# Dilated attention: the third pattern accumulated on the second in PSUM, its masks multiplied on Pool

### What does this kernel compute?

```
for window, dilation in ((128, 1), (512, 4), (2048, 16)):
    half = window // (2 * dilation)              # 64
    scores = q . k(p + dilation*j), |j| <= half  # times HEAD_DIM ** -0.5; keys outside are masked
    s = sum(exp(scores - m));  o = sum(exp(scores - m) * v) / s;  lse = m + log(s)
w = softmax(lse over the three patterns)
attn = sum(w * o) * silu(g_a)
mix = concat(attn, fourier branch);  y = x + mix @ w_out
```

### What was edited?

The second and the third pattern now share groups: group 4+r holds residue r of dilation 4 (two blocks) and residues r, r+4, r+8, r+12 of dilation 16 (two blocks), so there are 8 groups instead of 12 and four blocks add up in PSUM in each of the last four. For that the columns of the second pattern stand in the order of the third (`columns`, `queries`), and its queries come from `q16`; `q4` is gone. The third pattern has no mask matmul: Pool multiplies a mask of 0 or 1 into `PT` after the exponential. The values run three steps behind the scores instead of two. All copies of the transposed values (`Vd`) are on VectorE. Ln, Exp and the product with the reciprocal are done in four parts of 512 columns, one after each of four exponentials.

```diff
-N_GROUPS = 12
+N_GROUPS = 8
-    groups = ([(1, [0], 4 * g) for g in range(4)] + [(4, [r], 0) for r in range(4)]
-              + [(16, list(range(4 * g, 4 * g + 4)), 0) for g in range(4)])
-    for g, (d, residues, j0) in enumerate(groups):
+    parts = ([(g, 1, [0], 4 * g) for g in range(4)]
+             + [(4 + r, d, [r] if d == 4 else [r, r + 4, r + 8, r + 12], 0) for r in range(4) for d in (4, 16)])
+    for g, d, residues, j0 in parts:
...
+def columns(t, p):
+    c0, ncol = p["c0"], p["ncol"]
+    if p["d"] == 4:
+        return t[:].rearrange("p (j m) -> p j m", j=4)[:, :, c0 // 4:(c0 + ncol) // 4]
+    return t[:, c0:c0 + ncol]
+def queries(q, q16, p):
+    q0, ncol = p["q0"], p["ncol"]
+    if p["d"] == 1:
+        return q[:, q0:q0 + ncol]
+    if p["d"] == 16:
+        return q16[:, q0:q0 + ncol]
+    r, m0 = q0 // 512, q0 % 512 // 4
+    return q16[:].rearrange("p (j r m) -> p r j m", j=4, r=4)[:, r, :, m0:m0 + ncol // 4]
+THIRD = [b for b in range(N_BLOCKS) if BLOCKS[b]["d"] == 16]
...
         def pool_program(h):
...
-                    if hd >= 1:
-                        h.wait_ge(s_sc, N_BLOCKS * hd - 8)
-                    h.tensor_copy(out=q4[:].rearrange("p (r m) -> p r m", r=4),
-                                  in_=qT[hd % 2][:].rearrange("p (m r) -> p r m", r=4)).then_inc(s_q4, 1)
...
...
+                if hd < 8:
+                    h.wait_ge(d_mk, 16)
+                    for b in THIRD:
+                        n = N_BLOCKS * hd + b
+                        m0 = BLOCKS[b]["mask"]
+                        h.wait_ge(s_pt, n + 1)
+                        h.tensor_tensor(out=PT[n % NP][:], in0=PT[n % NP][:], in1=mk[:, m0:m0 + 512],
+                                        op=ALU.mult).then_inc(s_pm, 1)
...
         def pe_scores(h, hd, b):
...
-            h.matmul(psc[n % 2][:], lhsT=ident[:], rhs=mk[:, block["mask"]:block["mask"] + 512], start=True, stop=False)
+            masked = block["d"] < 16
+            if masked:
+                h.matmul(psc[n % 2][:], lhsT=ident[:], rhs=mk[:, block["mask"]:block["mask"] + 512],
+                         start=True, stop=False)
...
         def pe_values(h, hd, b):
...
+            if block["d"] < 16:
+                h.wait_ge(s_pt, n + 1)
+            else:
+                h.wait_ge(s_pm, 8 * hd + THIRD.index(b) + 1)
...
         def pe_program(h):
...
-                if n >= 2:
-                    pe_values(h, (n - 2) // N_BLOCKS, (n - 2) % N_BLOCKS)
+                if n >= 3:
+                    pe_values(h, (n - 3) // N_BLOCKS, (n - 3) % N_BLOCKS)
...
         def act_program(h):
...
-                    if hd + 1 < 8 and VT_AFTER.get(b, 1) % 2 == 0:
-                        act_vd(h, hd + 1, VT_AFTER[b])
-                if n >= N_BLOCKS + 4 and (n - 4) % N_BLOCKS == 0:
-                    hd = (n - 4) // N_BLOCKS - 1
-                    h.wait_ge(s_aD, 8 * (hd + 1))
-                    h.activation(out=accD[hd % 2][:], in_=accD[hd % 2][:], func=AF.Ln).then_inc(s_lnD, 1)
-                    h.wait_ge(s_lnD, hd + 1)
-                    h.activation(out=accD[hd % 2][:], in_=accD[hd % 2][:], func=AF.Exp, scale=-1.0).then_inc(s_reD, 1)
+                if n >= N_BLOCKS + 4 and (n - 4) % N_BLOCKS < 4:
+                    hd, part = (n - 4) // N_BLOCKS - 1, (n - 4) % N_BLOCKS
+                    cols = slice(512 * part, 512 * part + 512)
+                    h.wait_ge(s_aD, 4 * (hd + 1))
+                    h.activation(out=accD[hd % 2][:, cols], in_=accD[hd % 2][:, cols], func=AF.Ln).then_inc(s_lnD, 1)
+                    h.wait_ge(s_lnD, 4 * hd + part + 1)
+                    h.activation(out=accD[hd % 2][:, cols], in_=accD[hd % 2][:, cols], func=AF.Exp,
+                                 scale=-1.0).then_inc(s_reD, 1)
...
         def dve_group(h, hd, b):
...
+            vN = aN[:].rearrange("p (m j r) -> p r j m", j=4, r=4)[:, r]
+            vD = aD[:].rearrange("p (m j r) -> p r j m", j=4, r=4)[:, r]
+            h.tensor_tensor(out=vN, in0=pnum[bank][:].rearrange("p (j m) -> p j m", j=4), in1=vN,
+                            op=ALU.add).then_inc(s_aN, 1)
+            h.tensor_tensor(out=vD, in0=pden[bank][:].rearrange("p (j m) -> p j m", j=4), in1=vD,
+                            op=ALU.add).then_inc(s_aD, 1)
...
         def dve_program(h):
...
-                if hd + 1 < 8 and VT_AFTER.get(b, 0) % 2 == 1:
+                if hd + 1 < 8 and b in VT_AFTER:
                     dve_vd(h, hd + 1, VT_AFTER[b])
-                if n >= N_BLOCKS + 5 and (n - 5) % N_BLOCKS == 0:
-                    hd = (n - 5) // N_BLOCKS - 1
-                    h.wait_ge(s_reD, hd + 1)
+                if n >= N_BLOCKS + 5 and (n - 5) % N_BLOCKS < 4:
+                    hd, part = (n - 5) // N_BLOCKS - 1, (n - 5) % N_BLOCKS
+                    cols = slice(512 * part, 512 * part + 512)
+                    h.wait_ge(s_reD, 4 * hd + part + 1)
```

More of the change, by code:

```diff
@@ L140 @@
 N_BLOCKS = 24
-N_GROUPS = 12
-MASK_ROW = "LLLLabRRRRLabababR"
+N_GROUPS = 8
+MASK_ROW = "LLLLRRRRLabababR"
+MASK_SECOND = {"LabR": 128 * len(MASK_ROW), "abab": 128 * len(MASK_ROW) + 512}
+MASK_COLS = 128 * len(MASK_ROW) + 1024
 def score_blocks():
     blocks = []
-    groups = ([(1, [0], 4 * g) for g in range(4)] + [(4, [r], 0) for r in range(4)]
-              + [(16, list(range(4 * g, 4 * g + 4)), 0) for g in range(4)])
-    for g, (d, residues, j0) in enumerate(groups):
+    parts = ([(g, 1, [0], 4 * g) for g in range(4)]
+             + [(4 + r, d, [r] if d == 4 else [r, r + 4, r + 8, r + 12], 0) for r in range(4) for d in (4, 16)])
+    for g, d, residues, j0 in parts:
         nq = 16 // d
@@ L168, in score_blocks @@
                     kinds += "".join("L" if i == 0 else "R" if i == nq else "b" if j == i else "a" for j in mine)
-            blocks.append(dict(group=g, d=d, r=residues[0], parity=parity, pieces=pieces,
-                               mask=128 * MASK_ROW.index(kinds)))
-    return blocks
+            blocks.append(dict(group=g, d=d, r=residues[0], pieces=pieces, first=parity == 0 and d < 16,
+                               last=parity == 1 and d != 4,
+                               mask=MASK_SECOND[kinds] if d == 4 else 128 * MASK_ROW.index(kinds)))
+    return blocks
+def columns(t, p):
[11 more added lines that the diff above has]
+    return q16[:].rearrange("p (j r m) -> p r j m", j=4, r=4)[:, r, :, m0:m0 + ncol // 4]
 BLOCKS = score_blocks()
+THIRD = [b for b in range(N_BLOCKS) if BLOCKS[b]["d"] == 16]
 N_VT = 9
@@ L210, in build @@
     rope_d = D("rope", [2, 32, 1024 + NT], F32)
-    masks_d = D("masks", [128, 128 * len(MASK_ROW)], BF16)
+    masks_d = D("masks", [128, MASK_COLS], BF16)
     dft_d = D("dft", [128, 48, 512], BF16)
@@ L298, in build @@
                 gaT = SB(s2, "gaT", [128, NT], BF16)
-                q4 = SB(s2, "q4", [128, NT], BF16)
                 q16 = SB(s2, "q16", [128, NT], BF16)
@@ L303, in build @@
                 accD = SBn(s2, "accD", 2, [128, NT], F32)
-                mk = SB(s2, "mk", [128, 128 * len(MASK_ROW)], BF16)
+                mk = SB(s2, "mk", [128, MASK_COLS], BF16)
                 psc = PSn(s2, "psc", 2, [128, 512], F32)
@@ L366, in build @@
         s_vt = sem("s_vt")
-        s_vdA = sem("s_vdA")
-        s_vdD = sem("s_vdD")
-        s_q4 = sem("s_q4")
+        s_vd = sem("s_vd")
         s_q16 = sem("s_q16")
@@ L372, in build @@
         s_pt = sem("s_pt")
+        s_pm = sem("s_pm")
         s_pv = sem("s_pv")
@@ L675, in pool_program @@
                 if hd >= 1:
-                    h.wait_ge(s_nD, hd)
+                    h.wait_ge(s_nD, 4 * hd)
                     h.wait_ge(d_ga, 16 * hd)
@@ L797, in pe_vtrans @@
             if n >= 2:
[L798 to L802, removed]
+                h.wait_ge(s_vd, n - 1)
             for j, (vi, k0, d) in enumerate(VT_GROUPS[g]):
@@ L815, in pe_scores @@
             if b == 8:
-                h.wait_ge(s_q4, hd + 1)
-            if b == 16:
                 h.wait_ge(s_q16, hd + 1)
@@ L820, in pe_scores @@
                 h.wait_ge(s_pt, n - 1)
-            q = {1: qT[sl], 4: q4, 16: q16}[block["d"]]
-            h.matmul(psc[n % 2][:], lhsT=ident[:], rhs=mk[:, block["mask"]:block["mask"] + 512], start=True, stop=False)
+            masked = block["d"] < 16
+            if masked:
+                h.matmul(psc[n % 2][:], lhsT=ident[:], rhs=mk[:, block["mask"]:block["mask"] + 512],
+                         start=True, stop=False)
             for k, p in enumerate(block["pieces"]):
-                d, k0, q0, c0, ncol = p["d"], p["first_key"], p["q0"], p["c0"], p["ncol"]
+                d, k0 = p["d"], p["first_key"]
                 last = k == len(block["pieces"]) - 1
-                m = h.matmul(psc[n % 2][:, c0:c0 + ncol], lhsT=kT[sl][:, k0:k0 + 127 * d + 1:d],
-                             rhs=q[:, q0:q0 + ncol], start=False, stop=last)
+                m = h.matmul(columns(psc[n % 2], p), lhsT=kT[sl][:, k0:k0 + 127 * d + 1:d],
```

(82 more changed lines are left out.)

### What did one profiled run look like?

The page is one execution under the profiler, slowest core; times in us unless marked ns, Lnnn a source line. Parts: engine busy times, 40 slices in busy tenths (PEclk is TensorE's granted clock), DMA queues, the critical chain, the costliest instruction groups (busy, mean ns, idle before and its releaser), DMA issues.

```text
span 1643.6 us, 25150 instructions; the slowest of 8 cores (1629.0 to 1643.6 us)
## 1 busy us (share of the span) xinstructions
PE 1503.8 (91%) x7954; PEld 749.4 (46%) x8108; DVE 687.3 (42%) x856; ACT 563.7 (34%) x875; POOL 437.1 (27%) x321
## 2 busy tenths in 40 slices
PE   0999799979999999999999999788888889989999
PEld 0344344434444444444445454365666644434444
DVE  3662242450543333333108783057787743312211
ACT  2441442431544444444232223167777710000000
POOL 2230220220226666656303321023332320100000
PEclk9999899999999999999999999989999999999999
DMA  9686475237542332122763322233223669697665
GB/s 208 193 237 179 106 192 164 65 128 191 125 107 62 72 74 74 54 67 70 153 150 93 93 72 71 68 123 139 92 94 126 205 194 190 113 183 163 165 154 145
DMA packets 113820, 211.87 MB, mean 129 GB/s; under 512 B 10336, under 2 KB 77024, under 8 KB 101856
## 3 DMA queue, kind: packets, MB, share of 16 engines
q1 hardware_dynamic: 91536, 167.79, 33.0%
q0 software_dynamic: 22160, 42.47, 16.8%
HBM read 193.97 MB, written 58.72 MB: 154 GB/s over the span
## 4 chain that ended last, share of the span: by engine, by line
PE 71%; DMA 9%; DVE 8%; ACT 5%; issue 4%; POOL 2%; SPq 0%; ACTq 0%; DVEq 0%; POOLq 0%
PE ps_pacc L722 44%; PE ps_py L907 12%; PE ps_po L891 5%; DMA sb_xq<-x_t 3%; DVE sb_sqb L1035 2%; POOL sb_xacc L594 2%; ACT sb_sqb L923 2%; DMA VS<-sb_ot 2%; DMA sb_xr<-x_own 2%; DVE sb_accN L1163 2%; DVE sb_accD L1165 2%; PE ps_pnum L855 1%; PE ps_pvt L804 1%; PE ps_psc L822 1%; PE ps_psc L826 1%
## 5 line engine op out<-in xcount | busy, mean ns | idle before, releaser
L722 PE MATMUL ps_pacc<-sb_hTa,sb_wbf 128*128 128x512 bf16 x3010 | 681.4, 383 | 19.8 <-ACT sb_ot L969 9.4
L722 PEld LDWEIGHTS ps_pacc<-sb_hTa,sb_wbf 128*128 128x128 bf16 x3072 | 302.1, 98 | 390.3 <-issue 36.6
L907 PE MATMUL ps_py<-sb_wo,sb_mixT 128*128 128x512 bf16 x1003 | 221.8, 380 | 8.2 <-DVE sb_yo L1202 5.3
L722 PE MATMUL ps_pacc<-sb_hTb,sb_wbf 128*128 128x512 bf16 x1002 | 223.5, 380 | 1.2
L907 PEld LDWEIGHTS ps_py<-sb_wo,sb_mixT 128*128 128x128 bf16 x1024 | 100.2, 98 | 129.8 <-issue 10.7
L722 PEld LDWEIGHTS ps_pacc<-sb_hTb,sb_wbf 128*128 128x128 bf16 x1024 | 100.4, 98 | 122.5 <-issue 2.6
L594 POOL TENSOR_TENSOR sb_xacc<-sb_xacc,sb_sqb 128x512 f32<-128x512 f32 x70 | 88.6, 1265 | 183.1 <-DVE sb_sqb L1035 183.0
L1007 ACT ACTIVATE sb_PT<-ps_psc 128x512 bf16<-128x512 f32 x192 | 113.7, 603 | 58.1 <-PE ps_psc L826 57.8
L607 POOL TENSOR_TENSOR sb_ot<-sb_t 32x512 bf16<-32x512 f32 x80 | 100.5, 1256 | 112.1 <-DVE sb_t L1129 111.7
L1202 DVE TENSOR_TENSOR sb_yo<-ps_py,sb_xr 128x512 f32<-128x512 f32 x64 | 44.3, 692 | 185.3 <-DMA sb_xr<-x_own 131.1
L969 ACT CAST sb_ot<-ps_pacc 128x512 bf16<-128x512 f32 x80 | 46.4, 583 | 190.8 <-PE ps_pacc L722 158.2
(11 more groups left out here) (87 smaller groups left out, 1545.1 us busy)
## 6 DMA issues: line engine op xcount, KB each, us to landing
sb_xq<-x_t SPq DMA_DIRECT2D x40, 1024.0 KB, 12.8
sb_wbf<-w_in POOLq DMA_DIRECT2D x32, 1024.0 KB, 11.2
sb_xr<-x_own SPq DMA_DIRECT2D x64, 256.0 KB, 5.2
y<-sb_yo SPq DMA_DIRECT2D x64, 256.0 KB, 3.5
VS<-sb_ot SPq DMA_DIRECT2D x64, 128.0 KB, 6.7
KS<-sb_ot SPq DMA_DIRECT2D x64, 128.0 KB, 1.9
US<-sb_ug SPq DMA_DIRECT2D x64, 128.0 KB, 1.9
sb_vT<-VS SPq DMA_DIRECT2D x8, 1024.0 KB, 5.3
```

The costliest lines, as they stand in the source:

```text
L722: m = h.matmul(pacc[a][:], lhsT=wbf[sl][:, c, 128 * it.sub:128 * it.sub + 128], rhs=src[:, c, :], start=c == 0, stop=c == 15)
L907: m = h.matmul(py[n % 4][:], lhsT=mixT[:, c, 128 * t:128 * t + 128], rhs=wt[:, c, l0:l0 + 512], start=c == 0, stop=c == 15)
```

### How long did it take before?

| profiled execution | 1645.13 us |
|---|---|
| span of its slowest core | 1643.6 us (cores 1629.0 to 1643.6) |
| TensorE busy | 1503.8 us (91%) |
| VectorE / ScalarE / Pool busy | 687.3 / 563.7 / 437.1 us |
| chain that ended last | TensorE 71%, DMA 9%, VectorE 8%, ScalarE 5%, issue 4%, Pool 2% |
| attention in that chain | VectorE accN L1163 2%, accD L1165 2%; TensorE pnum L855 1%, pvt L804 1%, psc L822 1% and L826 1% |

### What was expected?

Attention was taken as bound by ScalarE in the first pattern, VectorE from the second. Gains of 0.5 us for each of six middle heads, 2.5 first, 5 last, some 5 overlap: 15 to 17 of 1647, giving 1631 us (1612 to 1645).

### What happened to the run time?

Change in run time: -0.6%.

The changed kernel takes 1637.08 us, the one before 1646.52 us in the same comparison: a ratio of 0.994, 95% interval 0.9923 to 0.9958. That is 9.4 us faster, a small gain, clear of noise by its interval. The medians count every run, also one of five of the changed kernel (1815.96 us), one of five before (1768.73 us) and one of four with the gate product in parts (1858.9 us) in which the cores of one die ran longer at a lower clock; the ratios and intervals leave these out.

The account below looks back on a forecast made before the run.

Parts of the forecast that it names:

- VectorE sets the pace from the second pattern on, and the change takes that limit away: Attention from the second pattern: VectorE's strided additions bind; halving them leaves TensorE setting the pace from the third group on.
- The forecast of 12.3 us for TensorE alone: Last twelve steps of a head: TensorE sets the pace at about 12.3 us, where it was 14.1.
- The values wait 1.3 us a head for Pool: First masks stand behind Pool's 4094 ns gate product, which starts near 13.8 us; the values wait 1.3 us a head.
- The first half gains nothing, since Ln and Exp in parts cost as much as the copies saved: First half of a head, on ScalarE: eight passes of about 0.6 us replace two taking 3.8, about cancelling the copies saved.
- The first head gains 2.5 us, having no old denominators: First attention head: 2.5 us gained, as it has no old denominators.
- The last head gains 5 us, having no transposes: Last attention head: 5 us gained, as it has no transposes.
- Another 5 us, since the modelled waits overlap: Added to the sum over the heads: some 5 us gained because the model's waits overlap in part.
- 0.5 us had been forecast: Each of six middle attention heads: 0.5 us gained.
- The rival for the slower side: Mask products of 1.27 us or more, later gate product: values wait 4 us a head, kernel 1655 us; no separate chance.

### Why was the prediction right in the sum and wrong in its terms?

The main cause of the small gain: what the regrouping brought was given back in the second half of each head, because the first mask products on Pool stood behind one gate product of 4.1 us that began only when the whole denominator had been inverted. With that product in four parts, and nothing else altered, the kernel took 1614.06 us instead of 1637.08: of a gain of 32.4 us (9.4 and 23.0) 23.0 had been lost there.

- *VectorE sets the pace from the second pattern on, and the change takes that limit away.* Right. The second half of a middle head (all but the first and the last) took 13.9 us before and takes 12.9 us with the masks on TensorE and 11.6 us with the masks on Pool and no wait; in that last form TensorE is busy for all of it. The forecast of 12.3 us for TensorE alone was 0.7 us too long.
- *The values wait 1.3 us a head for Pool.* The mechanism was the right one, gate product and all; the size was not. The trace has two waits of together 2.0 us in five of the six middle heads and 2.3 us in the sixth, and behind them a fall of TensorE's clock to its lower level (1.2 of 2.4 GHz) in 39 of the 48 middle heads, worth about 1.6 us each time (a second half of 15.5 us, and of 13.9 us where the clock stayed). That fall was no term of the sum. Together it is 3.7 us of a middle head (30.5 us, and 26.8 us with the gate product in parts). The Trainium skill describes, in "TensorE: Matmul & The Clock Gate", section "HAM oscillation — how this bites in real kernels", a kernel in which a wait of about 3 to 5 us for transfers came back in every round of its loop and the clock fell anew in every round. Here the waits were shorter, the clock still fell in 39 of 48 rounds, and with the wait removed it fell in none.
- *The first half gains nothing, since Ln and Exp in parts cost as much as the copies saved.* Wrong by 1.4 us a head (16.6 to 15.2 us): the two did not cancel. In the first half of a middle head Ln and Exp took 3.8 us in two passes and take 5.0 us in eight, 1.2 us more, but ScalarE is rid of two copies of transposed values there, 1.0 us each. That ScalarE holds it was right: in one middle head it runs without waiting for another engine from 1164.60 to 1175.53 us, and with the four Ln passes left out the first half takes 12.7 us. Part of the gain is a clock that no longer falls there: one block of 3.9 us of Ln and Exp had been followed by a fall in 12 of 48 middle heads before, all in the first half, at 1.1 us each (0.3 us on the mean), and by none after. The remaining few tenths were not taken apart.
- *The first head gains 2.5 us, having no old denominators.* It gained 3.9 us (26.8 to 22.9), of which about 1 us is a clock that was low at its start on five of the eight cores before; on the other three it took 25.7 to 25.8 us. Without that the gain is about 2.9 us, so this term was sized about right.
- *The last head gains 5 us, having no transposes.* It gained 0.6 us (33.2 to 32.6). It has the wait for Pool too, and its end is a chain of masks, values and two additions: 5.4 us from the start of the last exponential to the Fourier part, as before (5.3 us). With the gate product in parts it gains 3.0 us, and with the masks on TensorE, where that end is 4.3 us long, 4.2 us: here the masks on Pool, and not only the gate product, make the end longer.
- *Another 5 us, since the modelled waits overlap.* There was no such gain in attention: it became 5.2 us shorter in all (243.4 to 238.2). About 1.7 us came from the start, where all copies of the first head's transposes are on VectorE (first transpose to first exponential 11.4 and 9.7 us), and the output projection was 2.8 us shorter (233.1 and 230.3 us), a difference that no run takes apart.

In a middle head, then, 2.3 us gained in the second half (13.9 to 11.6) and 1.4 us in the first were taken back by 3.7 us of waits and clock: 30.6 us before and 30.5 us after, where 0.5 us had been forecast. That the sum (15 to 17 us forecast, 9.4 us measured) came out as near as it did was luck: too small a loss in the second half and too small a gain in the first stood against each other, and the 5 us forecast for overlap in attention did not come, while some 4.4 us that no term had forecast came from the start and the output projection.

The rival for the slower side was that mask products which are themselves too slow, with a later gate product, make the values wait 4 us a head. A loss of nearly that size did come (3.7 us), but not from the mask products: at 1162 ns each they come in time in the middle heads as soon as they start in time. In the Trainium skill, "GPSIMD Engine Reference", section "3.1 Elementwise — side-by-side cycle accounting", an addition of two fp32 tensors of 2048 columns is given with 4497 ns on GpSimd and 2293 ns on VectorE. The trace agrees about: the gate product of 2048 columns took 4089 ns on Pool, and VectorE's product with the reciprocal, of the same size, 2293 ns before the change. The price on Pool was not the surprise; the place in its order was.

### What carries over to other kernels?

When a new duty on the critical path is put on an engine that had slack, look at what stands in front of it in that engine's order and when that may start: here 7.7 us of idle time were followed by a 4.1 us job exactly when the short jobs came due, and cutting the long job into the parts in which its input becomes ready was worth 23 us. Count a recurring wait of TensorE at more than its length where the clock can fall behind it: here it did in 39 of 48 heads, and 2.0 us of waits became about 3.6. And where a stage has another limit in each half, price each half by itself: here VectorE's relief could show only in the second half, and there Pool's order hid it.

### What was not expected of the hardware?

A wait of TensorE of 1.7 us (2.1 us in the fourth head), once in about 30 us, was followed by a fall of the granted clock to half in 39 of 48 middle heads; the other nine, with the same wait, kept the full clock. The second half of a head then reads 15.5 or 13.9 us. With the masks back on TensorE, or with the gate product in parts, no middle head had one. On three cores the fall came from the second head on, on another only from the fifth; on every core, once it had come in one middle head, it came in all the later ones, so the nine spared heads all lie ahead of the first fall. What decides when the first one comes is not shown by these runs.
